# Eight experts in another order, with their TensorE products grouped by tile width, the last two added by one-hot products, and another inverse root in the final norm

## The edit

Places are mapped to ranks by a list, so that a 64-token expert stands at place 2 and the two others at places 6 and 7. Inside a phase (gate, up or down) the products of two loads are issued in 64-wide tiles first and then, for wide experts, in 32-wide tiles; a slot is given back after its 32-wide products. The last six loads go to ring slots 2 to 7, so that slots 0 and 1 can hold gathered rows and the last expert's tiles earlier. The rows of place 6 no longer go to HBM; both places 6 and 7 are added by one-hot products, and the gather of the rows waits only for the rows of places 0 to 5. In the final norm, the logarithm and exponential on ScalarE become an add and a reciprocal on VectorE and a square root on ScalarE.

```diff
 BIG = 5
+RANK = [0, 1, 5, 2, 3, 4, 6, 7]
 MRING = 10
...
-MPASSES = [len([u for u in range(96) if u % MRING == n]) for n in range(MRING)]
+MSLOT = [n % MRING for n in range(90)] + [2, 3, 4, 5, 6, 7]
+MPASSES = [MSLOT.count(n) for n in range(MRING)]
...
-        Gw2 = reg(20480, 2, 128)
+        Gw2 = [reg(20480, 2, 128), reg(31936, 2, 128)]
...
-        GT2 = reg(32960, N)
+        GT2 = [reg(32960, N), reg(30976, N)]
...
-        aTL = mring[6][:, 0:64 * FFE].rearrange("p (i s) -> p i s", i=FFE)
-        ysL = mring[7][:, 0:512]
+        aTL = reg(6144, FFE, 64)
+        ysL = reg(7168, 512)
...
-            return x < BIG
+            return RANK[x] < BIG
...
-                    return sp.value_load(offs[0:1, 8 + x:9 + x], min_val=0, max_val=7) if x else 0
+                    return sp.value_load(offs[0:1, 8 + RANK[x]:9 + RANK[x]], min_val=0, max_val=7) if x else 0
...
-                        freed(*MLOADS[n - MRING])
+                        freed(*MLOADS[max(u for u in range(n) if MSLOT[u] == slot)])
...
-                    slot, n = MNTH[u] % MRING, MNTH[u] // MRING
-                    pe.wait_ge(S(f"ring{slot}"), 16 * (PASSES[slot] + n + 1))
+                    slot, n = MSLOT[MNTH[u]], MNTH[u]
+                    pe.wait_ge(S(f"ring{slot}"), 16 * (PASSES[slot] + MSLOT[0:n + 1].count(slot)))
...
-                    for s in range(4):
-                        w = loaded((x, kind, s))
-                        for k in range(2 * s, 2 * s + 2):
-                            wk_ = w[:, FF * (k % 2):FF * (k % 2) + FF]
-                            for h in range(2):
-                                for t in range(2):
-                                    c0 = 704 * t + 352 * h
-                                    last = mm(banks[h][64 * t:64 * t + 64, 0:352], xg[:, k, 0:64], wk_[:, c0:c0 + 352],
-                                              k == 0, k == KT - 1)
-                            if wide(x):
-                                last = narrow(banks[2], xg[:, k, 64:96], k, wk_)
-                        used(last, x, kind, s)
+                    for s0 in (0, 2):
+                        w = {}
+                        for s in (s0, s0 + 1):
+                            w[s] = loaded((x, kind, s))
+                            for k in (2 * s, 2 * s + 1):
+                                for h in range(2):
+                                    for t in range(2):
+                                        c0 = FF * (k % 2) + 704 * t + 352 * h
+                                        last = mm(banks[h][64 * t:64 * t + 64, 0:352], xg[:, k, 0:64],
+                                                  w[s][:, c0:c0 + 352], k == 0, k == KT - 1)
+                            if not wide(x):
+                                used(last, x, kind, s)
+                        for s in (s0, s0 + 1) if wide(x) else ():
+                            for k in (2 * s, 2 * s + 1):
+                                last = narrow(banks[2], xg[:, k, 64:96], k, w[s][:, FF * (k % 2):FF * (k % 2) + FF])
+                            used(last, x, kind, s)
+
+                def scatter(j, ys):
+                    for c in range(2):
+                        for h in range(2):
+                            hp = slice(64 * h, 64 * h + 64)
+                            last = mm(P[2 * c + h][:, :], GT2[j][hp, 128 * c:128 * c + 128], ys[hp, :], j == 0, j == 1)
+                    return last
 
                 def down(x):
                     aT = aTA if x < 7 else aTL
-                    for s, (i0, i1) in enumerate(PARTS):
-                        w = loaded((x, "down", s))
-                        for i in range(i0, i1):
-                            wi = w[:, D * (i - i0):D * (i - i0) + D]
-                            for t in range(2):
-                                last = mm(P[6][64 * t:64 * t + 64, :], aT[:, i, :], wi[:, 512 * t:512 * t + 512],
-                                          i == 0, i == FFE - 1)
-                            if wide(x):
-                                last = narrow_down(P[7], aTB[:, i, :], i, wi)
-                        used(last, x, "down", s)
+                    for s0 in (0, 2):
+                        w = {}
+                        for s in (s0, s0 + 1):
+                            w[s] = loaded((x, "down", s))
+                            for i in range(*PARTS[s]):
+                                for t in range(2):
+                                    c0 = D * (i - PARTS[s][0]) + 512 * t
+                                    last = mm(P[6][64 * t:64 * t + 64, :], aT[:, i, :], w[s][:, c0:c0 + 512],
+                                              i == 0, i == FFE - 1)
+                            if not wide(x):
+                                used(last, x, "down", s)
+                        for s in (s0, s0 + 1) if wide(x) else ():
+                            for i in range(*PARTS[s]):
+                                c0 = D * (i - PARTS[s][0])
+                                last = narrow_down(P[7], aTB[:, i, :], i, w[s][:, c0:c0 + D])
+                            used(last, x, "down", s)
+                        if x == 7 and s0 == 0:
+                            pe.wait_ge(S("m_ys"), ys_done(7))
+                            pe.wait_ge(S("m_act"), 8)
+                            scatter(0, ys64)
...
                 pe.wait_ge(S("m_ys"), ys_done(8))
-                pe.wait_ge(S("m_act"), 8)
                 assert START["last1"] == tick.n
                 tick.n += 1
-                for c in range(2):
-                    for h in range(2):
-                        hp = slice(64 * h, 64 * h + 64)
-                        last = mm(P[2 * c + h][:, :], GT2[hp, 128 * c:128 * c + 128], ysL[hp, :])
-                done(last)
+                done(scatter(1, ysL))
...
                 centred(c)
+            dve.wait_ge(S("summed"), 4)
+            inverse(st[:, 4:6], 1.0 / D, 1e-5)
             rooted()
...
-            table(ACT.Ln)
+            table(ACT.Sqrt)
             for c in range(2):
                 act_.wait_ge(S("vector_step"), 2 * len(STEPS) + c + 1)
                 r, mean, var = backm[:, 2 * c, :], st[:, 2 * c + 1:2 * c + 2], st[:, 4 + c:5 + c]
                 mark(fn(junk2, r, ACT.Identity, scale=-1.0 / D, accum_out=mean), "scalar_step")
-                A(fn(junk2, r, ACT.Square, bias=mean, accum_out=var))
-            A(fn(st[:, 4:6], st[:, 4:6], ACT.Ln, scale=1.0 / D, bias=eps(1)))
-            inverse_root(st[:, 4:6])
+                mark(fn(junk2, r, ACT.Square, bias=mean, accum_out=var), "summed")
+            root(st[:, 4:6], 4)
...
                 pool.wait_ge(S("slots_ready"), 1)
-                e = pool.value_load(offs[0:1, 15:16], min_val=0, max_val=7)
-                mark(g_.tensor_copy(kw2.unsqueeze(2), KW2[:, :, bass.ds(e, 1)]), "pool_set")
-                for x in range(7):
-                    if x < 6:
-                        pool.wait_ge(S("m_up"), x + 1)
-                        columns(x + 2)
-                    off = pool.value_load(offs[0:1, 16 + x:17 + x], min_val=0, max_val=8 * SPAN - CAP0)
+                for j in range(2):
+                    e = pool.value_load(offs[0:1, 8 + RANK[6 + j]:9 + RANK[6 + j]], min_val=0, max_val=7)
+                    mark(g_.tensor_copy(kw2[j].unsqueeze(2), KW2[:, :, bass.ds(e, 1)]), "pool_set")
+                for x in range(6):
+                    pool.wait_ge(S("m_up"), x + 1)
+                    columns(x + 2)
+                    off = pool.value_load(offs[0:1, 16 + RANK[x]:17 + RANK[x]], min_val=0, max_val=8 * SPAN - CAP0)
...
-                pool.wait_ge(S("m_yout"), rows_done(7))
+                pool.wait_ge(S("m_yout"), rows_done(6))
...
                     m_sweep()
+                    pool.wait_ge(S("m_used"), MUSED[7, "gate", 1])
                     bring_back()
```

More of the change, by code:

```diff
@@ L373, in build @@
         mring = [reg(2048 + 3072 * n, 3072) if n < 6 else ws[:, 3072 * (n - 6):3072 * (n - 5)] for n in range(MRING)]
-        aTL = mring[6][:, 0:64 * FFE].rearrange("p (i s) -> p i s", i=FFE)
-        ysL = mring[7][:, 0:512]
+        aTL = reg(6144, FFE, 64)
+        ysL = reg(7168, 512)
         KW2 = small[:, 896:928].rearrange("p (q e) -> p q e", q=4)
-        kw2 = small[:, 928:932]
+        kw2 = [small[:, 928:932], small[:, 932:936]]
         SPAN = 288
@@ L670, in m_sweep @@
                 for n, (x, kind, s) in enumerate(MLOADS):
-                    slot = n % MRING
+                    slot = MSLOT[n]
                     if n == 0:
@@ L1209, in m_sweep @@
                         if x == 0:
-                            pe.wait_ge(S("one_hot"), 3)
+                            pe.wait_ge(S("one_hot"), 4)
                             b = job("gt1", 0)
-                            for c in range(2):
-                                last = turn(b[:, 128 * c:128 * c + 128], Gw2[:, c, :])
+                            for j in range(2):
+                                for c in range(2):
```

(22 more changed lines are left out.)

## The computation

```python
def _moe(h, router, wg, wu, wd):                  # 8 experts, 1024 -> 1408 -> 1024
    probs = jax.nn.softmax((hf @ router).astype(F32), axis=-1)
    top_p, top_i = lax.top_k(probs, TOP_K_2)      # TOP_K_2 = 2
    top_p = top_p / jnp.sum(top_p, -1, keepdims=True)
    gates = jnp.sum(jax.nn.one_hot(top_i, N_EXPERTS_2, dtype=F32) * top_p[..., None], axis=1)
    ...
    for e in range(N_EXPERTS_2):
        out = out + gates[:, e:e + 1] * _swiglu(hf, wg[e], wu[e], wd[e])

h = _layer_norm(DN_ALPHA * h + f, ln2_g[l], ln2_b[l])   # (x - mean) * rsqrt(var + 1e-5) * g + b
```

## Where the time went without the edit

| what | value |
|---|---|
| time, median of 3 runs | 2831.24 us (2830.93 to 2832.09) |
| the profiled execution's own time | 2827.09 us |
| its span | 2825.3 us |
| TensorE (PE) busy over the span | 2619.2 us, 93% |
| VectorE (DVE) / ScalarE (ACT) / GpSimd (POOL) busy | 31% / 18% / 13% |
| mean DMA rate over the span | 255 GB/s |
| one load of gate or up weights (24 and 32 loads) | 1408 KB |
| one load of down weights | 1536 KB, the last of each expert 1024 KB |
| the eight experts: first matmul to end of span | 2454.69 to 2825.3 us |

### Its profile

One profiled execution on the slowest core, in us unless ns is written; L12 is line 12 of the kernel. 1 busy time (PEld: TensorE's weight loads), 2 busy tenths in 40 slices (PEclk: granted clock), 3 DMA queues, 4 the chain that ended last, 5 costly groups with the idle time before them and its releaser, 6 DMA issues. The chain is left out here.

```text
span 2825.3 us, 38566 instructions
## 1 busy us (share of the span) xinstructions
PE 2619.2 (93%) x15501; PEld 1518.7 (54%) x15501; DVE 866.6 (31%) x1608; ACT 521.4 (18%) x1064; POOL 370.0 (13%) x487
## 2 busy tenths in 40 slices
PE   7999999998999999999898689999999999899995
PEld 4446766686333433334333268778887778622232
DVE  4666255212111111111111135541012546322124
ACT  2111122301212112111121031331002232200001
POOL 2010234100111111101111100211010021000000
PEclk9999999999999999999999899999999999899998
DMA  7334220337999999999999951236533211679997
GB/s 254 135 142 163 103 90 30 118 121 286 408 419 420 419 420 419 419 420 419 419 420 419 419 188 60 68 131 225 165 133 107 90 61 38 273 272 421 355 411 321
DMA packets 165400, 720.64 MB, mean 255 GB/s; under 512 B 13108, under 2 KB 42384, under 8 KB 103648
## 3 DMA queue, kind: packets, MB, share of 16 engines
q1 hardware_dynamic: 158576, 699.44, 62.6%
q0 software_dynamic: 6240, 18.50, 1.7%
q10 hardware_dynamic: 400, 0.15, 0.0%
HBM read 705.07 MB, written 12.98 MB: 254 GB/s over the span
## 5 line engine op out<-in xcount | busy, mean ns | idle before, releaser
L774 PE MATMUL P<-R 128*64 128x512 f32 (+12 forms) x7568 | 1051.3, 437 | 82.2 <-DMA R<-in_w_down 25.9
L774 PEld LDWEIGHTS P<-R 128*64 128x64 f32 (+5 forms) x7568 | 498.9, 145 | 599.1 <-issue 453.0
L774 PE MATMUL P<-R,WS 128*128 128x256 f32 (+2 forms) x1932 | 515.3, 430 | 11.3 <-DMA R<-in_moe_w_down 4.1
L2666 ACT ACTIVATE R<-P 128x512 f32<-128x512 f32 (+3 forms) x410 | 199.0, 490 | 1763.2 <-PE P L774 1422.3
L774 PE MATMUL P<-WS,R 128*32 128x256 f32 (+6 forms) x2776 | 464.8, 497 | 31.9 <-DMA WS<-in_w_down 12.7
L774 PEld LDWEIGHTS P<-R,WS 128*128 128x128 f32 (+1 forms) x1932 | 360.0, 190 | 150.4 <-issue 102.1
L774 PE MATMUL P<-xT,WS 128*128 128x256 f32 (+2 forms) x1728 | 400.2, 385 | 9.3 <-ACT xT L2666 3.5
L774 PEld LDWEIGHTS P<-xT,WS 128*128 128x128 f32 (+2 forms) x1728 | 317.5, 188 | 71.0 <-issue 21.1
L774 PEld LDWEIGHTS P<-WS,R 128*32 128x32 f32 (+3 forms) x2776 | 166.0, 134 | 288.0 <-issue 227.5
L1788 DVE TENSOR_TENSOR R<-P,R 128x512 f32<-128x512 f32 (+2 forms) x158 | 88.4, 573 | 575.8 <-PE P L774 480.4
L3216 POOL PARTITION_BROADCAST R<-R x180 | 120.6, 670 | 703.4 <-DVE R L1788 323.3
(11 more groups left out here) (210 smaller groups left out, 878.1 us busy)
## 6 DMA issues: line engine op xcount, KB each, us to landing
R<-in_w_gate_up SPq DMA_DIRECT2D x167, 1024.0 KB, 26.5
WS<-in_w_gate_up SPq DMA_DIRECT2D x89, 1024.0 KB, 26.6
R<-in_w_down SPq DMA_DIRECT2D x85, 1024.0 KB, 26.6
WS<-in_w_in SPq DMA_DIRECT2D x60, 1024.0 KB, 7.5
WS<-in_w_down SPq DMA_DIRECT2D x43, 1024.0 KB, 26.5
R<-in_moe_w_gate SPq DMA_DIRECT2D x24, 1408.0 KB, 12.0
WS<-in_w_mod SPq DMA_DIRECT2D x24, 1024.0 KB, 7.6
R<-in_moe_w_up SPq DMA_DIRECT2D x16, 1408.0 KB, 11.6
```

Source lines behind the costliest of these rows:

```text
L774: return nc.tensor.matmul(out, lhsT, rhs, start=start, stop=stop, skip_group_check=True)
L2666: return nc.scalar.activation(out, in_, f, **kw)
```

## Expected

TensorE was taken to bound the kernel where the wide experts run, DMA at the end. Transfers 20 us, early gather 4.2 us and table load 1.3 us sum to 26 us, so 2805 us, range 2794 to 2818 us.

## Measured

Change in run time: -0.7%.

| | before | after |
|---|---|---|
| time, median (lowest to highest), 4 runs each | 2831.66 us (2830.93 to 2832.76) | 2811.09 us (2810.14 to 2815.28) |
| the profiled execution's own time | 2827.09 us | 2811.0 us |
| its span | 2825.3 us | 2809.2 us |
| first expert matmul to the end of the last down | 2454.69 to 2804.34: 349.65 us | 2455.44 to 2793.52: 338.08 us |
| from there to the end of the span | 20.96 us | 15.68 us |

The ratio of after to before is 0.993, 95% interval 0.9913 to 0.9947: 20.6 us faster, forecast were 26. The profiled execution of before lay 4 us under its timed runs, so the two traces differ by 16.1 us. Of these, 11.6 us lie in the experts and 5.3 us behind them; the first expert matmul came 0.75 us later.

A forecast was written before the change was run, and what follows sets the result against it.

The forecast's parts named there:

- Grouping: In gate, up and down of wide experts: fewer tile-width changes save 1.6 us per phase, 24 us over 15 wide phases.
- The transfer term: Weight loads after the second gate: 275 us at 424 GB/s from near 2505 us, ending near 2782 us, 20 us gained.
- DMA never to be throttled after the second gate: From the second gate's end, near 2505 us: wide places lag DMA slowly, the 64-token expert at place 2 catches up.
- The extra one-hot products fall into TensorE's idle time: At the end of the experts: the added one-hot products, 1.99 us, were to cost nothing.
- The end: Behind the experts: early gather removes the sums' 4.2 us wait, and the norm's second table load, 1.28 us, goes.
- The way to a slower kernel that was named: Places 3 to 5: grouping saves nothing, nine wide phases each wait 3.4 us more; about 2857 us; slower: chance 0.03.
- 20 + 4.2 + 1.3 us: Whole kernel: transfers no longer throttled, early gather, and second table load gone; sum 26 us.

## Afterwards

### Why the prediction was right in direction, and where its sum was too large

**The main cause is what was forecast: weight transfers stopped waiting for TensorE.** The weights stream through a ring of ten slots, and a load waits until the products that read its slot are done. Before, DMA moved 334 to 351 GB/s from 2640 to 2680 us; after, 422 to 424 GB/s. With the change but the old order of experts the kernel took 2812.18 us, with the change but alternating tile widths 2817.77 us, with both put back 2833.14 us, against 2811.09 us for the whole change and about 2833 us for the kernel before. The grouping alone gives nearly the whole gain and the order alone about two thirds of it. They don't add, because behind both stands one limit: the rate of the transfers, 420 to 427 GB/s in the windows from 2520 to 2780 us of the kernel after.

**Grouping: the mechanism was right, the size a little small.** Forecast were 1.6 us per wide phase from fewer changes of tile width; a gate went from 16.58 to 14.85 us (1.73 us, six pairs of changes fewer) and the first down from 17.4 to 14.8 us (2.6 us, nine pairs fewer). The Trainium skill states, in "TensorEngine Tiling (Array Packing)", section "Key Properties", that changing the tiling mode drains TensorE. The trace fits that: its weight loader rests 0.54 to 0.57 us at a change of width and 0.15 to 0.17 us otherwise in the gate.

**The transfer term was the one that was mis-sized: 20 us forecast, 11.9 us measured from the landing of the last weights before (2802.3 us) to that after (2790.4 us).** Its own figures, 275 us from 2505 us on, give an end at 2780 us and not the 2782 us that it names. The step that failed is "DMA never to be throttled after the second gate", with transfers at 424 GB/s from 2505 us to their end. The first down's weights are loaded ahead of the second gate's but used after them, so they hold four of the ten slots, and DMA rested from 2496 until 2508 us. From 2505 to 2520 us it moved 4.1 MB (90, 420 and 313 GB/s over 5 us each); at 424 GB/s it would have been 6.4 MB, a difference of 5.3 us. The windows from 2520 to 2780 us, at 423 GB/s, gave nothing of this back. Most of the other 5 us between 2780 and 2790.4 us can be estimated from the same trace: from 2780 to 2790 us, as the last loads ran out, DMA moved 305 GB/s in the mean (2.8 us), 117.1 MB went over the queues from 2505 us on instead of 116.5 (1.5 us), and 423 for 424 GB/s is 0.6 us. That the rest delays the end was shown by loading the first down's four pieces in the order of use: 2796.92 us, with the experts 13.3 us shorter. That is more than 5.3 us because the forecast had taken the rest up to 2505 us as given.

**"The extra one-hot products fall into TensorE's idle time" failed too, by a small amount.** The products that add the rows of the last expert but one were put between the second and the third load of the last down. The third load landed at 2788.0 us, but TensorE worked from 2784.36 to 2793.52 us without a pause and came to it only at 2789.01 us. It ended 3.1 us behind the last weights; before, it was 2.0 us (2802.3 to 2804.34 us). Put in front of that down, the products left the experts 1.2 us shorter in the trace, which is about that difference.

**The end: 5.5 us forecast, 5.3 us measured, and right that its gather is not free.** From the last down to the end of the span it is 15.68 us instead of 20.96, by trace 4.2 us ahead of the sums and 1.1 us in sums and norm; no run took the two apart. But with the end alone (order and grouping as before) the kernel took 2833.14 us against 2833.39 us, as its experts took 6.7 us longer in the trace. The gather, moved from behind the weights into their stream, costs there what it saves at the end: without it (rows left out) the experts took 332.90 instead of 338.08 us, in one trace of each, and the 5.2 us are about the time of its 2.1 MB at 422 GB/s (5.0 us). With the 1.2 us of the one-hot products that is 6.4 of the 6.7 us. The forecast had put these bytes into the transfer term, which is why its sum did not count them as a gain. The Trainium skill says in "DMA: Bandwidth & Descriptors", section "Issuing engines are not separate DMA queues", that transfers started by different engines run on the same 16 DMA engines and interleave; that agrees with the 5.2 us, the gather being issued by GpSimd and the weights by SyncE.

The way to a slower kernel that was named (slots held to the end of a group make the loads of places 3 to 5 wait) did not come: windows of that stretch show 420 to 427 GB/s. Its mechanism shows at the first down, where the next load went out 7.0 us after the down began (2500.36 to 2507.36 us), against 5.0 us before (2504.58 to 2509.58 us).

In the sum, 20 + 4.2 + 1.3 us, the end stood (5.3 for 5.5 us). The transfers gained 11.9 us instead of 20, and TensorE ended 1.1 us further behind them, which leaves 10.8 us at the end of the last down; with 5.3 us that is the traced difference of 16.1 us. The timed difference (20.6 us) is 4.5 us larger than the traced one: the traced execution of the kernel before was 4 us faster than its timed runs, for reasons that stay open.

### What to carry to other kernels

Where a stage turns from compute bound to transfer bound on its way, do not add up two changes that relieve the same early limit: here 15.4 and 21.0 us gave 22.1 us together. Compute the transfers' floor from the last hold-up on, and look for that hold-up first: a rest of 12 us ahead of the limited stretch cost 13.3 us here. This ring gives slots back in the order of use, so load in the order of use: four pieces loaded too early caused that rest, and moving them is a one-line change. Moving a transfer from behind a full stream into it took its latency off the end here, but not its bytes.

### What the runs showed of the hardware that had not been expected

A change between tiles 64 and 32 columns wide and back cost TensorE 0.29 us in float32 at a granted clock of 1.00 (2.4 GHz): 1.73 us for six pairs in a gate, 2.6 us for nine pairs in a down.

TensorE's granted clock fell near the end of the experts in the kernel after: 0.91 of full in the mean from 2740 to 2760 us and 0.83 from 2760 to 2780 us, a mix of its levels of 2.4 and 1.2 GHz; groups of 16 records that take 2.59 us took 4.28 and 3.75 us. Ahead of them TensorE had waited 2.04 and 2.07 us for loads; it was busy 13.46 of the 20 us from 2740 us on. Without the gather (its rows left out) the waits there were 0.57 to 1.75 us, TensorE was busy 15.08 and 14.54 of 20 us, and the clock stayed at 1.00, as these windows of that run show:

```profile
2740.00:2760.00 20.00, 15.08 (x96) 6.56 (x96) 4.01 (x6) 0.82 (x2) 3.81 (x4) 1.00 1.01 424
2760.00:2780.00 20.00, 14.54 (x72) 4.76 (x70) 12.41 (x14) 0.60 (x1) 0.00 (x0) 1.00 1.01 424
```

As the transfers went on at their rate in that stretch (421 and 422 GB/s), the slower clock is not seen to have moved the end; no run separated it.
